# A streaming encoder step on eight cores: the last merge and the last two gate-up products move from GpSimd to VectorE, and the Silu table load moves behind a bank copy

## The chip, the cores and the metric

The program runs on the 8 cores of one Trainium2 chip, the same instructions on each core. A time is device microseconds (us) of the slowest core. A core has TensorE for matrix products, VectorE and ScalarE for elementwise work, GpSimd as a third elementwise engine that reads and writes only the on-chip buffer, and SyncE, which here issues the transfers. Each engine works through its own queue in order; semaphores order the engines among each other.

## The reference

One layer of a hybrid encoder, on 1024 prompt frames and 8 decode streams of 16 frames, all in float32:

```
xn = rmsnorm(x)
h, B, C, q, k, v, g_conv, g_attn = split(xn @ w_in)
y_conv = B * causal_conv3(C * h)
y_attn = sliding_window_attention(q, k, v, sinks)
x = x + (sigmoid(g_conv) * y_conv + sigmoid(g_attn) * y_attn) @ w_out
xf = rmsnorm(x)
y = x + (silu(xf @ w_gate) * (xf @ w_up)) @ w_down
```

It returns y and the new convolution rows, keys and values. The width is 1024, the hidden width of the last two lines 2816, that is 22 tiles of 128.

## The kernel before, in words

**Data.** Each core takes 128 prompt frames and one decode stream of 16, so 144 columns (TC) go through the output projection and the feed-forward part, with the model width on the 128 partitions (8 tiles, KT). Ahead of the columns of its own frames a core keeps a halo for attention and convolution, so the mixing part has 146 columns (MC).

**Units.** All weights come as one stream of 63 units of 1 MB: a unit is 128 x 2048, two 128-column tiles over the whole depth. Units 0 to 21 are the keys, queries, values and the four products of the convolution branch, 22 to 25 (`ga`) the attention gate, 26 to 29 (`out`) the output projection, 30 to 51 (`ffn`) one gate tile and one up tile each, 52 to 62 (`down`) the down projection. SyncE loads them in order into five raw buffers; the load of unit n waits until VectorE has split unit n - 5.

**Two-part products.** From unit 6 on, operands are split: a high part rounded to the float32r type and a low part that is the rest. ScalarE rounds a weight unit (L573), three units ahead; VectorE subtracts to get the low part (L728), two units ahead. TensorE then runs, for each step over the depth, a pair (`both`): high weights by high and low columns (288 wide, L368), and low weights by high columns (144 wide, L370). ScalarE copies the second half of a bank pair out (`part`, L589), and VectorE adds the first half to it (`whole`, L767). Units n and n + 2 share a bank pair, so unit n + 2 starts when unit n's bank is read.

**Around the merge.** For each `ga` unit ScalarE takes the tanh of the gate, VectorE multiplies it into the attention output (L818, semaphore `gate_used`), GpSimd adds the convolution branch in two instructions, for the 16 decode columns and the 128 own ones of two tiles (L297, L298), ScalarE rounds the sum (`merged_high`, L638) and VectorE subtracts (`merged_low`, L850). So pair i, two of the eight tiles, is ready for the output projection. The high and low steps of pair i run in the turn of the next unit; those of the last pair stand ahead of everything else in unit 26's turn on ScalarE, and behind unit 28's weight split on VectorE. TensorE runs units 26 and 27 together, in three cuts over the depth: steps 0 to 3 of both units, then 4 and 5, then 6 and 7, which need the last pair. When such a unit is done VectorE adds the residual (L825, L827), ScalarE scales and rounds (L622) and squares (L624), and VectorE subtracts (L844).

**Around the second norm.** Units 30 and 31 run together too, in the cuts 0 to 5 and 6 and 7, with the sums of squares of units 28 and 29 between them. ScalarE takes the root (L629) and, with a one-column Silu into a spare buffer (L631), has the Silu table loaded; then it copies unit 30's bank (L589). VectorE takes the reciprocal (L834).

**Gate-up.** For tile f, GpSimd multiplies the two halves of `whole` with the reciprocal root (`gu`, L306), ScalarE takes the Silu of the first half (`glu`, L642), GpSimd multiplies it with the second half (`hid`, L312). For each two tiles ScalarE rounds them (L645), and VectorE subtracts (`hidden_lo`, L855). TensorE's first down tile takes the hidden tiles in order, 22 pairs, and waits at every second pair for `hid_lo`.

**Down.** The eight down tiles run over 22 pairs each; ScalarE copies (L721), VectorE adds twice (L941, L943), SyncE stores.

The order on each engine is written out by hand: one loop over the units on each engine, with `split_at`, `between` and `read` in a fixed order in each turn.

Of the kernel before, what the change touches and what calls it, by code (L numbers as in the profile page):

```python
# [19 lines left out]
ALU = mybir.AluOpType  # L20
# [4 lines left out]
P = 128  # L25
# [6 lines left out]
FT = D_FF // P  # L32
# [103 lines left out]
def build(nc, io):  # L136
    ctx = ExitStack()
    with ctx:  # L138
# [6 lines left out]
        def overlay(*groups):  # L145

            out, top = [], 0
            for group in groups:
                with ExitStack() as inner:
# [60 lines left out]
                                                                 sem("gate_used"), sem("tails_done"))  # L210
        merged_ready, merged_hi, merged_lo = sem("merged_ready"), sem("merged_hi"), sem("merged_lo")
        residual, x2_hi, x2_lo = sem("residual"), sem("x2_hi"), sem("x2_lo")
        x2_sq_done, ss2_done, root2_done, rms2_done = sem("x2_sq_done"), sem("ss2_done"), sem("root2_done"), sem("rms2_done")
        gu_ready, silu_done, hid_ready, hid_hi, hid_lo = (sem("gu_ready"), sem("silu_done"), sem("hid_ready"), sem("hid_hi"),
                                                          sem("hid_lo"))
        down_done, y_part_ready, y_ready = sem("down_done"), sem("y_part_ready"), sem("y_ready")
        stored = sem("stored")
# [55 lines left out]
        def _(gp):  # L273
# [19 lines left out]

            for i in range(PAIRS):
                gp.wait_ge(gate_used, PAIRS + i + 1)
                m, o_p, c = (b[:, 2 * i:2 * i + 2, :] for b in (merged, o, conv))
                gp.tensor_tensor(m[:, :, 0:DEC_T], o_p[:, :, 0:DEC_T], c[:, :, 0:DEC_T], ALU.add)  # L297
                gp.tensor_tensor(m[:, :, DEC_T:], o_p[:, :, OWN0:], c[:, :, OWN0:], ALU.add).then_inc(merged_ready, 1)  # L298

            for f in range(FT):  # L300
                if f == 0:
                    gp.wait_ge(rms2_done, 1)
                gp.wait_ge(bank_read, BANK_READS[U_FFN + f])
                if f >= 2:
                    gp.wait_ge(hid_ready, f - 1)  # L305
                gp.tensor_tensor(gu[:, f % 2], whole[:, f % 2, :, 0:TC],  # L306
                                 rms2[:, :].unsqueeze(1).broadcast_to([P, 2, TC]), ALU.mult).then_inc(gu_ready, 1)
                gp.wait_ge(gu_ready, f + 1)
                gp.wait_ge(silu_done, f + 1)  # L309
                if f >= 4 and f % 2 == 0:  # L310
                    gp.wait_ge(hid_lo, f // 2 - 1)
                gp.tensor_tensor(hid[:, f % 4, :], silu[:, f % 2, :], gu[:, f % 2, 1, :], ALU.mult).then_inc(hid_ready, 1)  # L312
# [253 lines left out]
        def _(act):  # L566
# [24 lines left out]
            def read(n):  # L591
# [33 lines left out]
                elif kind == "ffn":  # L625
                    f = n - U_FFN
                    if f == 0:
                        act.wait_ge(ss2_done, 1)
                        act.activation(root2[:, :], banks[:, 7, 0:TC], ACT.Sqrt, bias=eps[:, :], scale=1.0 / D)\  # L629
                            .then_inc(root2_done, 1)  # L630
                        act.activation(spare[:, 2:3], eps[:, :], ACT.Silu)  # L631
                    low_part(n, TC)
                    if f:
                        glu(f - 1)
# [5 lines left out]
            def glu(f):  # L640
                act.wait_ge(gu_ready, f + 1)
                act.activation(silu[:, f % 2, :], gu[:, f % 2, 0, :], ACT.Silu).then_inc(silu_done, 1)  # L642
                if f % 2:
                    act.wait_ge(hid_ready, f + 1)
                    act.activation(hid_parts[:, f - 1:f + 1, 0, :], hid[:, f % 4 - 1:f % 4 + 1, :], ACT.Copy).then_inc(hid_hi, 1)  # L645
# [54 lines left out]
            for n in range(U_DOWN):  # L700
                if n == U_OUT:
                    merged_high(PAIRS - 1)
                for m in split_at(n, SLOTS - 1):
# [20 lines left out]
        def _(dve):  # L724
# [44 lines left out]
            def read(n):  # L769
# [40 lines left out]
                elif kind == "ga":  # L810
                    i, g = n - U_GA, gate_number(n)
                    add_parts(n, w, MC)
                    if i:
# [4 lines left out]
                    dve.scalar_tensor_tensor(out=o_p, in0=gate[:, g % 2], scalar=1.0, in1=o_p, op0=ALU.add, op1=ALU.mult)\  # L818
                        .then_inc(gate_used, 1)
                elif kind == "out":  # L820
                    i = n - U_OUT
# [8 lines left out]
                elif kind == "ffn":  # L830
# [4 lines left out]
                    if f >= 2:  # L835
                        dve.wait_ge(gu_ready, f - 1)
                    add_parts(n, w[:, :, 0:TC], TC)
                    if f >= 3 and f % 2:
                        hidden_lo((f - 3) // 2)

            def x2_low(i):
# [4 lines left out]
                ins.then_inc(x2_lo, 1)  # L846

            def merged_low(i):
                dve.wait_ge(merged_hi, i + 1)
                dve.tensor_tensor(merged_parts[:, 2 * i:2 * i + 2, 1, :], merged[:, 2 * i:2 * i + 2, :],  # L850
                                  merged_parts[:, 2 * i:2 * i + 2, 0, :].bitcast(F32), ALU.subtract).then_inc(merged_lo, 1)

            def hidden_lo(i):
# [60 lines left out]
            for n in range(U_DOWN):  # L914
                for m in split_at(n, SLOTS - 2):
                    split_lo(m)
                if n == U_OUT:
                    merged_low(PAIRS - 1)
                if U_OUT < n < U_FFN:
# [13 lines left out]
                between(2 * n + 1)  # L933
            hidden_lo(FT // 2 - 1)
            for n in range(U_DOWN, UNITS):
# [110 lines left out]
```

## Time and profile before

| | |
|---|---|
| three runs | 312.07, 319.71, 322.13 us; median 319.71 |
| profiled execution | 310.73 us |
| its slowest core, core 2 | span 309.0 us from first to last instruction |
| the other cores | 305.6 to 307.4 us |
| mean granted TensorE clock | 0.976 on core 2, 0.983 to 0.994 on the others |
| busy on core 2 | TensorE 288.0 us, VectorE 226.7, ScalarE 171.4, GpSimd 77.4 |
| moved | 68.75 MB, 223 GB/s on average |

The span is told for the slowest core. Busy times of different engines overlap, so they don't add up to the span; a wait costs time only where the engine that sets the end waits. The granted clock is a share of full speed: 1.00 is 2.4 GHz, 0.50 is 1.2 GHz.

### The profile page before, as it was taken

The page shows a single profiled execution, that of the slowest core. Times are in us where ns is not written, and L with a number is a line of the kernel's source. Part 1 is how long each engine was busy: PE and PEld are TensorE (multiplying, and loading weights), DVE is VectorE, ACT ScalarE, POOL GpSimd, SP SyncE. Part 2 cuts the span into 40 slices and gives each one's busy share as a digit, 9 for nine tenths or more (in the row PEclk, how much of TensorE's full clock was granted, in tenths as well). Part 3 has the DMA queues.
Part 4 walks back from the last instruction along what each step waited for, and adds up shares of the span by engine and source line. Part 5 has one row for each costly group of instructions (what it writes and reads, how often), then busy time and mean ns, then how long its engine had stood idle before and what let it go on. Part 6 is the DMA issues. An engine that isn't in the chain of part 4 may idle for free. (4 is left out here: it accounts for less than half of the span.)

```text
span 309.0 us, 5530 instructions; the slowest of 8 cores (305.6 to 309.0 us)
## 1 busy us (share of the span) xinstructions
PE 288.0 (93%) x2274; PEld 273.8 (89%) x2274; DVE 226.7 (73%) x280; ACT 171.4 (55%) x257; POOL 77.4 (25%) x67
## 2 busy tenths in 40 slices
PE   0889978899999999999989989999999999899996
PEld 0669967698989898989879989999999999899995
DVE  0276099999897988896769765968787787697631
ACT  1203332765667386947658666757575757665500
POOL 1100000000000000003730036777778685300000
PEclk9988899899999999999998999999999999999999
DMA  6999761974757756566674738494959596789100
GB/s 132 263 319 311 264 256 41 347 219 164 243 216 248 235 199 215 194 212 222 249 274 140 269 136 290 188 333 176 338 189 332 206 325 216 274 258 348 30 12 19
DMA packets 12690, 68.75 MB, mean 223 GB/s; under 512 B 1892, under 2 KB 3704, under 8 KB 4728
## 3 DMA queue, kind: packets, MB, share of 16 engines
q1 hardware_dynamic: 12664, 68.39, 64.4%
q8 instruction: 18, 0.29, 0.4%
q14 instruction: 8, 0.07, 0.1%
HBM read 67.49 MB, written 0.90 MB: 221 GB/s over the span
## 5 line engine op out<-in xcount | busy, mean ns | idle before, releaser
L728 DVE TENSOR_TENSOR w_parts<-raw,w_parts 128x2048 fp32r<-128x2048 f32 x57 | 134.9, 2372 | 0.0
L573 ACT ACTIVATE w_parts<-raw 128x2048 fp32r<-128x2048 f32 x57 | 108.9, 1912 | 11.2 <-PE banks L370 6.5
L368 PE MATMUL banks<-x_parts,w_parts 128*128 128x288 f32 x352 | 87.5, 343 | 1.0 <-DVE whole L767 0.9
L368 PE MATMUL banks<-xn_parts,w_parts 128*128 128x292 f32 x320 | 82.0, 347 | 1.0 <-DVE q_raw L780 0.9
L370 PE MATMUL banks<-x_parts,w_parts 128*128 128x144 f32 x352 | 80.9, 230 | 0.0
L370 PE MATMUL banks<-xn_parts,w_parts 128*128 128x146 f32 x320 | 74.0, 231 | 0.0
L368 PEld LDWEIGHTS banks<-x_parts,w_parts 128*128 128x128 f32 x352 | 66.3, 188 | 1.5 <-issue 1.2
L370 PEld LDWEIGHTS banks<-x_parts,w_parts 128*128 128x128 f32 x352 | 67.5, 192 | 0.0
L368 PEld LDWEIGHTS banks<-xn_parts,w_parts 128*128 128x128 f32 x320 | 60.8, 190 | 4.2 <-issue 3.6
L370 PEld LDWEIGHTS banks<-xn_parts,w_parts 128*128 128x128 f32 x320 | 61.9, 193 | 0.1
L368 PE MATMUL banks<-hid_parts,w_parts 128*128 128x288 f32 x176 | 43.1, 340 | 1.2 <-DVE hid_parts L855 1.2
L306 POOL TENSOR_TENSOR gu<-whole,rms 128x288 f32<-128x288 f32 x22 | 37.6, 1710 | 23.7 <-DVE whole L767 23.3
L297 POOL TENSOR_TENSOR merged<-o,conv 128x32 f32<-128x32 f32 x4 | 8.9, 2232 | 131.2 <-DVE o L818 131.2
L370 PE MATMUL banks<-hid_parts,w_parts 128*128 128x144 f32 x176 | 40.3, 229 | 0.0
L368 PEld LDWEIGHTS banks<-hid_parts,w_parts 128*128 128x128 f32 x176 | 33.1, 188 | 1.3 <-DVE hid_parts L855 1.3
L370 PEld LDWEIGHTS banks<-hid_parts,w_parts 128*128 128x128 f32 x176 | 33.7, 191 | 0.0
L767 DVE TENSOR_TENSOR whole<-banks,part 128x288 f32<-128x288 f32 (+1 forms) x38 | 17.3, 454 | 22.1 <-ACT part L589 22.1
L312 POOL TENSOR_TENSOR hid<-silu,gu 128x144 f32<-128x144 f32 x22 | 25.8, 1172 | 21.5 <-ACT silu L642 10.2
L368 PE MATMUL banks<-merged_parts,w_parts 128*128 128x288 f32 x64 | 17.9, 366 | 2.3 <-DVE merged_parts L850 1.5
L360 PEld LDWEIGHTS banks<-xw,raw 128*128 128x128 f32 x128 | 18.8, 213 | 0.5
L360 PE MATMUL banks<-xw,raw 128*128 128x146 f32 x128 | 18.9, 312 | 0.0
L348 PE MATMUL banks<-xw,raw 128*128 128x274 f32 x32 | 10.2, 479 | 7.9 <-DMA raw<-in_w 7.9
(126 smaller groups left out, 275.8 us busy)
## 6 DMA issues: line engine op xcount, KB each, us to landing
raw<-in_w SPq DMA_DIRECT2D x62, 1024.0 KB, 6.4
x<-in_x SPq DMA_DIRECT2D x4, 274.0 KB, 7.8
raw<-in_w SPq DMA_DIRECT2D x4, 256.0 KB, 9.4
out_y<-y SPq DMA_DIRECT2D x8, 72.0 KB, 2.1
keys_s<-in_cache_k SPq DMA_DIRECT2D x1, 128.0 KB
cache_v<-in_cache_v SPq DMA_DIRECT2D x1, 128.0 KB
out_k_own<-keys SPq DMA_DIRECT2D x1, 128.0 KB, 7.2
out_v_own<-v SPq DMA_DIRECT2D x1, 128.0 KB, 5.2
```

The lines of the kernel that those rows point to most:

```text
L297: gp.tensor_tensor(m[:, :, 0:DEC_T], o_p[:, :, 0:DEC_T], c[:, :, 0:DEC_T], ALU.add)
L306: gp.tensor_tensor(gu[:, f % 2], whole[:, f % 2, :, 0:TC], rms2[:, :].unsqueeze(1).broadcast_to([P, 2, TC]), ALU.mult).then_inc(gu_ready, 1)
L312: gp.tensor_tensor(hid[:, f % 4, :], silu[:, f % 2, :], gu[:, f % 2, 1, :], ALU.mult).then_inc(hid_ready, 1)
L348: mm = pe.matmul(pair(U_K)[:, t, 0:XC], block_of(U_K, 2 * k + t), xw[:, k, :], start=(k == 0), stop=(k == KT - 1))
L360: mm = pe.matmul(pair(n)[:, t, 0:MC], block_of(n, KT * t + k), xw[:, k, S0:], start=(k == 0), stop=(k == KT - 1))
L368: pe.matmul(out[:, 0:2 * width], block_of(n, i, 0), parts[:, k, :, :].rearrange("p e c -> p (e c)"), start=first, stop=last, skip_group_ch ...
L370: return pe.matmul(out[:, 0:width], block_of(n, i, 1), parts[:, k, 0, :], start=False, stop=last, skip_group_check=True)
L573: act.activation(w_parts[:, m % SLOTS, 0, :], raw[:, n % RAW, :], ACT.Copy).then_inc(w_hi, 1)
L728: dve.tensor_tensor(w_parts[:, m % SLOTS, 1, :], raw[:, n % RAW, :], w_parts[:, m % SLOTS, 0, :].bitcast(F32), ALU.subtract).then_inc(w_lo, 1)
L767: dve.tensor_tensor(out, pair(n)[:, :, 0:cols], part[:, n % 2, :, 0:cols], ALU.add).then_inc(bank_read, 1)
```

## The change

Three edits. The last pair's merge (both adds, the rounding, the subtraction) is done by VectorE in one block, `last_merge`, right behind the last gate product and so ahead of unit 28's weight split; ScalarE's and VectorE's steps for it at the head of unit 26 are gone. The Silu table load goes behind unit 30's bank copy on ScalarE. For the hidden tiles 20 and 21 VectorE does the multiplication with the reciprocal root (for tile 21 in two halves, the gate half first), the product with the Silu, the rounding copy and the subtraction, `last_tile`; GpSimd ends with tile 19. `last_tile(20)` stands ahead of `hidden_lo` for tiles 18 and 19.

```diff
@@ -209,10 +209,12 @@
         u_ready, conv_step, gate_ready, gate_used, tails_done = (sem("u_ready"), sem("conv_step"), sem("gate_ready"),
                                                                  sem("gate_used"), sem("tails_done"))
         merged_ready, merged_hi, merged_lo = sem("merged_ready"), sem("merged_hi"), sem("merged_lo")
+        last_merged, last_high = sem("last_merged"), sem("last_high")
         residual, x2_hi, x2_lo = sem("residual"), sem("x2_hi"), sem("x2_lo")
         x2_sq_done, ss2_done, root2_done, rms2_done = sem("x2_sq_done"), sem("ss2_done"), sem("root2_done"), sem("rms2_done")
         gu_ready, silu_done, hid_ready, hid_hi, hid_lo = (sem("gu_ready"), sem("silu_done"), sem("hid_ready"), sem("hid_hi"),
                                                           sem("hid_lo"))
+        last_gu, last_hid, last_hid_hi = sem("last_gu"), sem("last_hid"), sem("last_hid_hi")
         down_done, y_part_ready, y_ready = sem("down_done"), sem("y_part_ready"), sem("y_ready")
         stored = sem("stored")
 
@@ -291,13 +293,13 @@
             gp.tensor_copy(x_own[:, :, 0:DEC_T], x[:, :, S0:S0 + DEC_T])
             gp.tensor_copy(x_own[:, :, DEC_T:], x[:, :, S0 + OWN0:]).then_inc(x_own_ready, 1)
 
-            for i in range(PAIRS):
+            for i in range(PAIRS - 1):
                 gp.wait_ge(gate_used, PAIRS + i + 1)
                 m, o_p, c = (b[:, 2 * i:2 * i + 2, :] for b in (merged, o, conv))
                 gp.tensor_tensor(m[:, :, 0:DEC_T], o_p[:, :, 0:DEC_T], c[:, :, 0:DEC_T], ALU.add)
                 gp.tensor_tensor(m[:, :, DEC_T:], o_p[:, :, OWN0:], c[:, :, OWN0:], ALU.add).then_inc(merged_ready, 1)
 
-            for f in range(FT):
+            for f in range(FT - 2):
                 if f == 0:
                     gp.wait_ge(rms2_done, 1)
                 gp.wait_ge(bank_read, BANK_READS[U_FFN + f])
@@ -628,8 +630,9 @@
                         act.wait_ge(ss2_done, 1)
                         act.activation(root2[:, :], banks[:, 7, 0:TC], ACT.Sqrt, bias=eps[:, :], scale=1.0 / D)\
                             .then_inc(root2_done, 1)
+                    low_part(n, TC)
+                    if f == 0:
                         act.activation(spare[:, 2:3], eps[:, :], ACT.Silu)
-                    low_part(n, TC)
                     if f:
                         glu(f - 1)
 
@@ -638,9 +641,13 @@
                 act.activation(merged_parts[:, 2 * i:2 * i + 2, 0, :], merged[:, 2 * i:2 * i + 2, :], ACT.Copy).then_inc(merged_hi, 1)
 
             def glu(f):
-                act.wait_ge(gu_ready, f + 1)
+                if f < FT - 2:
+                    act.wait_ge(gu_ready, f + 1)
+                else:
+                    act.wait_ge(hid_ready, f - 1)
+                    act.wait_ge(last_gu, f - (FT - 2) + 1)
                 act.activation(silu[:, f % 2, :], gu[:, f % 2, 0, :], ACT.Silu).then_inc(silu_done, 1)
-                if f % 2:
+                if f % 2 and f < FT - 1:
                     act.wait_ge(hid_ready, f + 1)
                     act.activation(hid_parts[:, f - 1:f + 1, 0, :], hid[:, f % 4 - 1:f % 4 + 1, :], ACT.Copy).then_inc(hid_hi, 1)
 
@@ -698,8 +705,6 @@
                                        ACT.Copy, scale=0.5).then_inc(o_ready, 1)
 
             for n in range(U_DOWN):
-                if n == U_OUT:
-                    merged_high(PAIRS - 1)
                 for m in split_at(n, SLOTS - 1):
                     split_hi(m)
                 between(2 * n)
@@ -817,6 +822,8 @@
                     o_p, c = o[:, 2 * i:2 * i + 2, :], conv[:, 2 * i:2 * i + 2, :]
                     dve.scalar_tensor_tensor(out=o_p, in0=gate[:, g % 2], scalar=1.0, in1=o_p, op0=ALU.add, op1=ALU.mult)\
                         .then_inc(gate_used, 1)
+                    if i == PAIRS - 1:
+                        last_merge()
                 elif kind == "out":
                     i = n - U_OUT
                     t = 2 * i
@@ -835,6 +842,17 @@
                     if f >= 2:
                         dve.wait_ge(gu_ready, f - 1)
                     add_parts(n, w[:, :, 0:TC], TC)
+                    if f == FT - 2:
+                        dve.wait_ge(bank_read, BANK_READS[n])
+                        dve.wait_ge(hid_ready, f - 1)
+                        dve.tensor_tensor(gu[:, f % 2], w[:, :, 0:TC], rms2[:, :].unsqueeze(1).broadcast_to([P, 2, TC]),
+                                          ALU.mult).then_inc(last_gu, 1)
+                    if f == FT - 1:
+                        dve.wait_ge(bank_read, BANK_READS[n])
+                        dve.wait_ge(hid_ready, f - 1)
+                        for e in range(2):
+                            dve.tensor_tensor(gu[:, f % 2, e, :], w[:, e, 0:TC], rms2[:, :], ALU.mult).then_inc(last_gu, 1)
+                        last_tile(f - 1)
                     if f >= 3 and f % 2:
                         hidden_lo((f - 3) // 2)
 
@@ -845,10 +863,37 @@
                                                    in1=x2_parts[:, k, 0, :].bitcast(F32), op0=ALU.mult, op1=ALU.subtract)
                 ins.then_inc(x2_lo, 1)
 
+            def last_merge():
+
+                t = 2 * (PAIRS - 1)
+                m, o_p, c = (b[:, t:t + 2, :] for b in (merged, o, conv))
+                high, low = merged_parts[:, t:t + 2, 0, :], merged_parts[:, t:t + 2, 1, :]
+                dve.wait_ge(gate_used, 2 * PAIRS)
+                dve.tensor_tensor(m[:, :, 0:DEC_T], o_p[:, :, 0:DEC_T], c[:, :, 0:DEC_T], ALU.add).then_inc(last_merged, 1)
+                dve.tensor_tensor(m[:, :, DEC_T:], o_p[:, :, OWN0:], c[:, :, OWN0:], ALU.add).then_inc(last_merged, 1)
+                dve.wait_ge(last_merged, 2)
+                dve.tensor_copy(high, m).then_inc(last_high, 1)
+                dve.wait_ge(last_high, 1)
+                dve.tensor_tensor(low, m, high.bitcast(F32), ALU.subtract).then_inc(merged_lo, 1)
+
             def merged_low(i):
                 dve.wait_ge(merged_hi, i + 1)
                 dve.tensor_tensor(merged_parts[:, 2 * i:2 * i + 2, 1, :], merged[:, 2 * i:2 * i + 2, :],
                                   merged_parts[:, 2 * i:2 * i + 2, 0, :].bitcast(F32), ALU.subtract).then_inc(merged_lo, 1)
+
+            def last_tile(f):
+
+                e = f - (FT - 2)
+                dve.wait_ge(silu_done, f + 1)
+                dve.wait_ge(last_gu, 1 + 2 * e)
+                dve.wait_ge(hid_hi, FT // 2 - 2)
+                dve.tensor_tensor(hid[:, f % 4, :], silu[:, f % 2, :], gu[:, f % 2, 1, :], ALU.mult).then_inc(last_hid, 1)
+                dve.wait_ge(last_hid, e + 1)
+                dve.tensor_copy(hid_parts[:, f, 0, :], hid[:, f % 4, :]).then_inc(last_hid_hi, 1)
+                dve.wait_ge(last_hid_hi, e + 1)
+                ins = dve.tensor_tensor(hid_parts[:, f, 1, :], hid[:, f % 4, :], hid_parts[:, f, 0, :].bitcast(F32), ALU.subtract)
+                if e:
+                    ins.then_inc(hid_lo, 1)
 
             def hidden_lo(i):
                 dve.wait_ge(hid_hi, i + 1)
@@ -914,8 +959,6 @@
             for n in range(U_DOWN):
                 for m in split_at(n, SLOTS - 2):
                     split_lo(m)
-                if n == U_OUT:
-                    merged_low(PAIRS - 1)
                 if U_OUT < n < U_FFN:
                     x2_low(n - 1 - U_OUT)
                 between(2 * n)
@@ -931,7 +974,7 @@
                     dve.tensor_tensor(xn_parts[:, :, 1, :], x[:, :, S0:], xn_parts[:, :, 0, :].bitcast(F32), ALU.subtract)\
                         .then_inc(xn_lo, 1)
                 between(2 * n + 1)
-            hidden_lo(FT // 2 - 1)
+            last_tile(FT - 1)
             for n in range(U_DOWN, UNITS):
                 for m in split_at(n, SLOTS - 2):
                     split_lo(m)
```

## Rows read from the trace of the kernel before

**Rows 1.** Timeline of TensorE around the merge: start us, us, engine, line, operation, idle before.
```profile
154.07 0.37 PE L368 MATMUL banks<-merged_parts,w_parts 128*128 128x288 f32 x1 [0.75 <-DVE whole L767]
...
157.77 0.34 PE L368 MATMUL banks<-merged_parts,w_parts 128*128 128x288 f32 x1
...
159.72 0.40 PE L368 MATMUL banks<-merged_parts,w_parts 128*128 128x288 f32 x1 [1.54 <-DVE merged_parts L850]
...
162.16 0.54 PE L368 MATMUL banks<-merged_parts,w_parts 128*128 128x288 f32 x1
...
164.77 0.34 PE L368 MATMUL banks<-merged_parts,w_parts 128*128 128x288 f32 x1
```

**Rows 2.** Timeline of ScalarE, VectorE and TensorE at the head of the gate-up stage.
```profile
179.55 1.28 ACT L631 ACT_TABLE_LOAD   x1
...
180.95 0.39 ACT L589 ACTIVATE part<-banks 128x288 f32<-128x288 f32 x1
...
179.56 1.05 DVE L834 RECIPROCAL rms<-root 128x144 f32<-128x144 f32 x1 [2.69 <-ACT root L629]
181.38 0.46 DVE L767 TENSOR_TENSOR whole<-banks,part 128x288 f32<-128x288 f32 x1 [0.76 <-ACT part L589]
...
179.82 0.23 PE L370 MATMUL banks<-x_parts,w_parts 128*128 128x144 f32 x1
...
181.98 0.37 PE L368 MATMUL banks<-x_parts,w_parts 128*128 128x288 f32 x1 [0.95 <-DVE whole L767]
```

**Rows 3.** Timeline of TensorE, VectorE and GpSimd at the start of the down projection.
```profile
261.52 0.34 PE L368 MATMUL banks<-hid_parts,w_parts 128*128 128x288 f32 x1
...
266.15 0.34 PE L368 MATMUL banks<-hid_parts,w_parts 128*128 128x288 f32 x1
...
267.71 0.40 PE L368 MATMUL banks<-hid_parts,w_parts 128*128 128x288 f32 x1 [1.15 <-DVE hid_parts L855]
...
260.69 0.45 DVE L767 TENSOR_TENSOR whole<-banks,part 128x288 f32<-128x288 f32 x1
...
263.81 0.46 DVE L767 TENSOR_TENSOR whole<-banks,part 128x288 f32<-128x288 f32 x1 [0.47 <-ACT part L589]
...
259.52 1.60 POOL L312 TENSOR_TENSOR hid<-silu,gu 128x144 f32<-128x144 f32 x1 [0.90 <-ACT silu L642]
```

**Rows 4.** Stretches: us, busy by engine, then clock, DMA, GB/s. Cores 2, 0, 2.
```profile
161.20:164.60 3.40, 3.40 (x17) 3.40 (x17) 3.37 (x6) 3.39 (x6) 0.00 (x0) 0.50 0.24 99
...
161.00:165.00 4.00, 4.00 (x34) 4.00 (x35) 3.97 (x6) 3.69 (x8) 0.00 (x0) 1.00 0.05 20
...
20.00:22.00 2.00, 2.00 (x15) 1.94 (x14) 1.14 (x1) 0.49 (x1) 0.00 (x0) 0.81 0.95 300
```

**Rows 5.** Timeline of VectorE, GpSimd and ScalarE around the merge and behind it.
```profile
155.24 0.46 DVE L818 SCALAR_TENSOR_TENSOR o<-gate,o 128x292 f32<-128x292 f32 x1
155.62 2.29 DVE L728 TENSOR_TENSOR w_parts<-raw,w_parts 128x2048 fp32r<-128x2048 f32 x1
...
160.95 0.46 DVE L825 TENSOR_TENSOR whole<-banks,x_own 128x288 f32<-128x288 f32 x1 [1.29 <-PE banks L370]
161.44 0.46 DVE L827 TENSOR_TENSOR x<-banks,whole 128x288 f32<-128x288 f32 x1
...
155.78 2.23 POOL L297 TENSOR_TENSOR merged<-o,conv 128x32 f32<-128x32 f32 x1 [1.42 <-DVE o L818]
...
174.23 1.91 ACT L573 ACTIVATE w_parts<-raw 128x2048 fp32r<-128x2048 f32 x1
```

**Rows 6.** Groups of VectorE by line and shape: count, busy us, mean ns, idle before.
```profile
L876 DVE SCALAR_TENSOR_TENSOR q_s<-q_raw,small,q_root 128x32 f32<-128x32 f32 x4 | 1.0, 246 | 0.0
...
L792 DVE COPY tails<-u 128x4 f32<-128x4 f32 x4 | 0.7, 170 | 0.1
...
L943 DVE TENSOR_TENSOR y<-y,x 128x144 f32<-128x144 f32 x8 | 2.5, 309 | 0.3
```

**Rows 7.** DMA issues of the page: count, KB each, median us from issue to landing.
```profile
raw<-in_w SPq DMA_DIRECT2D x62, 1024.0 KB, 6.4
```

## The prediction, made before the changed kernel was run

> **What bounds the kernel now.** I read the page first: TensorE works in nearly all of the span, and the chain that ended last is its products with short pieces of other engines between them. So time comes only out of TensorE's idle time or out of its clock, and the other engines matter where they make it wait. Next I read the waits of TensorE, then the timeline at each wait that the change can reach. There are three, on every core and with nearly the same length. Before the output projection's products of the last pair TensorE is idle for 1.54 us until the low half of the merge is there [rows 1]. At the head of the gate-up stage it is idle for 0.95 us until unit 30's bank is read [rows 2]. In the first down tile it is idle for 1.15 us until the last hidden pair is split [rows 3]. Last I read the granted clock by stretches. Behind the first of these waits it stood at 0.50, the level of 1.2 GHz, for 3.4 us on the slowest core, core 2; cores 1, 4, 5 and 7 show such a stretch too, core 0 (its row is here), 3 and 6 do not [rows 4].
>
> **The merge.** Before, the last product with the gate starts on VectorE at 155.24; GpSimd's two adds follow, ScalarE rounds, VectorE subtracts, and TensorE starts at 159.72, where its own turn was one pair (0.24 us) behind 157.77, at 158.01 [rows 1, 5]. GpSimd's 128x32 add takes 2.23 us, and VectorE's 2.29 us weight split lies over it [rows 5]. After, all four steps stand on VectorE behind the gate product, ahead of that split. Prices: a 128x32 instruction of VectorE takes 0.246 us [rows 6]; a 128x292 one 0.46 us, so 0.43 for 128x256 as an estimate; the subtraction 0.46; a dependent instruction starts 0.03 to 0.04 behind the end of the last one (160.95 + 0.46 against 161.44) [rows 5]. The trace has no rounding copy of this size on VectorE: below, a 128x4 copy takes 0.170 us, above, a two-operand instruction of the same width 0.46 [rows 5, 6]; I take 0.42, as nothing near shows a copy at twice the rate. Sum: 155.70 + 0.04 + 0.25 + 0.43 + 0.04 + 0.42 + 0.04 + 0.46 = 157.4, between 157.1 and 157.45 by the ends. TensorE's turn is 158.01, so that wait goes whole: 1.71 us.
>
> What stands behind it on VectorE: the split of unit 28 goes from 155.62 to 157.3, and ends at 159.6 instead of 157.9. TensorE needs it at unit 28, near 160.5, so it is covered by 0.9 us. Its end also lets SyncE issue the load of unit 33, 1.7 us later than now; a load lands 6.4 us behind its issue [rows 7], at 166.0, and is rounded by ScalarE now at 174.23, then some 3 us earlier [rows 5]: 5 us to spare. VectorE's sum for unit 26 is next; TensorE ends that unit at about 159.2, and the split ends at 159.6, less 0.08 of overlap. So the sum starts at 159.5, unit 26's bank is free 0.49 + 0.46 later, and unit 28 starts at about 160.5 instead of 162.16 [rows 1, 5]. The term is 1.66 us; 2.2 us if nothing were late, 0 if the VectorE steps took as long as GpSimd's. ScalarE loses its wait for GpSimd there; nobody waits for what it then does early.
>
> **The clock.** From 162.16 to 164.77 TensorE runs six pairs in 2.61 us, which at 0.244 take 1.46 [rows 1]: 1.15 us. What it did before the clock fell was to idle for 0.75 and 1.54 us within 6 us; behind the single waits of 0.95 and 1.15 us the same view shows 1.00 on all eight cores. With the 1.54 gone I take the full 1.15; the ends are 0 and 1.15.
>
> **The Silu table.** Now the table load starts on ScalarE at 179.55, the bank copy follows at 180.95, VectorE's sum at 181.38, and TensorE at 181.98 [rows 2]. Unit 30's last product ends at 179.82 + 0.23 = 180.05, so the copy goes at 180.09 and ends at 180.48; VectorE is in its reciprocal until 179.56 + 1.05 = 180.61. The sum starts at 180.55 (with the overlap of 0.08) and not at 181.38: 0.83 us. Behind the copy: load until 181.78, the one-column Silu, the weight rounding (1.9 us) from 181.9, and unit 31's copy at 183.7, its sum at 184.14, bank free at 184.6. TensorE, started at 181.15, needs that bank 16 pairs later, at 185.1. Covered by 0.4 us; this is the nearest cover in the change. Ends: 0 and 0.95.
>
> The trace has 1.40 us from the start of the load to the bank copy behind it, the one-column Silu included [rows 2]. The Trainium skill, ScalarE: Activation LUTs, section What ACT_TABLE_LOAD costs, gives 1283 ns for the load, as here, and a drain of about 1380 ns more. By that, unit 31's copy would come 1.4 us later, TensorE would wait 1.0 us at unit 33, and the sum of the whole change would be 3.3 instead of 4.26 us. That drain does not show in the rows, and the row decides.
>
> **The last two products.** On VectorE tile 20's product goes behind the sum at 260.69, from 261.19 for 0.45; the split of unit 53 shifts by 0.4 and ends at 263.84. TensorE needs it at pair 16, at 265.4 (261.52 plus 16 pairs of 0.2437, by 19 pairs to 266.15) [rows 3]. Unit 51's sum keeps its 263.81, as it waits for ScalarE. Behind it, with 0.31 us for 128x144 [rows 6] and starts 0.23 apart where nothing depends (the same overlap of 0.08): two products 264.31 to 264.84, tile 20's product to 265.07, copy to 265.40, subtraction to 265.75; then, now behind these, the low half of tiles 18 and 19 to 266.13; then tile 21: product to 266.35, copy to 266.68, subtraction to 267.03. TensorE's pair 18 has its turn at 265.90 and starts at 266.19; pair 20 starts at 267.09 instead of 267.71. The term is 0.62 us. Copies between 0.170 and 0.31 make it 0.6 to 0.9. The split of unit 54 starts at 266.95 and ends at 269.2; TensorE needs it 12 pairs on, at 270.0.
>
> The new waits of VectorE for GpSimd's tiles 18 and 19 cost nothing: 19, the later, ends at 259.52 + 1.60 = 261.12, and VectorE asks for it at 264.3 [rows 3].
>
> **Sum.** 1.66 + 1.15 + 0.83 + 0.62 = 4.26 us off core 2. Its span goes from 309.0 to 304.7. Core 6, the next with 307.4, had no slow stretch; there unit 28 waits for a bank free at 161.44 + 0.46, so it gains 1.45 + 0.83 + 0.62 = 2.9, to 304.5, and core 2 or its like still ends last. The profiled execution took 310.73, 1.73 us around its span; it becomes **306.5 us**, 1.4% less. The runs shown lie above the profiled execution: fastest 312.07, median 319.71. The gain is the same few us on each base, so against the median it would read 315.4.
>
> **Rivals.**
> 1. *The clock falls all the same.* The idle of 0.75 us for unit 25's bank at 154.07 stays [rows 1], and unit 28 waits some 0.4 us. For it: five of eight cores fell in this place. Against it: single waits elsewhere left 1.00. Gain 3.1: 307.6.
> 2. *GpSimd is locked out at the end.* Tile 19's product ends at 261.12, and VectorE's new product starts at 261.19 with a split right behind. Its 1.60 us lie under a split already [rows 3]. If it slips past 261.19 it may end only behind the next split, about 264.2: unit 51's copy and sum, and all behind it, come 3.0 us later, and TensorE starts pair 20 at 270.1, 2.4 later than now. The rest gains 3.6; together 1.2: 309.5.
> 3. *The merge is not quicker on VectorE.* If the 128x32 add is slow for its shape and not for the split over it, the four steps end near 159.3, and unit 26's sum is late by what TensorE wins. Gain 1.45: 309.3. Against it: 0.246 us for that width on VectorE [rows 6].
> 4. *Slower: the granted clock of a long dense stretch.* Near the span's start the clock stood at 0.81 in eight rows of 2 us in a row, from 18 to 34 us, with TensorE busy in most of them [rows 4]. If denser work brought that level in the gate-up stage (80 us), each us there would cost 0.235, up to 19 us: 325. It decides from 18 us on, where it eats 4.26. Against it: the gate-up stage is as dense already, at 1.00 on all cores.
> 5. *The load holds ScalarE for longer behind a copy.* If another 1.40 us, what now lies from load to copy [rows 2], stood ahead of unit 31's copy, unit 33 would wait 1.0 us. Gain 3.3: 307.5. Against it: load and copy follow each other without such a gap now.
>
> **How the numbers follow.** Forecast 0.60; rival 1 0.16; 2 0.08; 3 0.06; 4 0.04; 5 0.06. Every wait closed whole would give 2.2 + 1.15 + 0.95 + 1.3 = 5.6, or 305.1; with some 0.3% between executions that is 304. Rivals 1, 2, 3 and 5 end at 309.5. The upper end must also hold the higher base of the runs shown: 319.71 less rival 1's 3.1 is 316.6. Range 304 to 316.5. Two per cent, about what a measurement of this kernel can tell from no change, is 6.2 us, more than all the waits together; faster by that 0.12, for what the trace of one execution hides on other bases, slower 0.04 by rival 4, within 0.84.
>
> **What would show it.** TensorE's wait for the low half of the merge is gone, with that half done near 157.4 and no stretch at 0.50 behind it. ScalarE's order becomes root, bank copy, table load, and TensorE's wait at unit 32 falls from 0.95 to about 0.1. In the first down tile two waits, about 0.3 before pair 18 and 0.4 before pair 20. Wrong would be a new wait at unit 28 over 1 us, a wait at unit 33, GpSimd's tile 19 ending behind VectorE's next split, or a clock below 1.00 in the gate-up stage.

## The result and the profile after

The changed kernel's runs have a median of 308.82 us (308.44 to 320.85), those of the kernel before, with one more run, 315.89 us (311.29 to 322.13). In some runs of either kernel one die's cores have a lower clock and end near 320 us; the ratio leaves those out. It is 0.990, with a 95% interval from 0.986 to 0.993: about 3.1 us less, between 2.1 and 4.2. The profiled execution took 308.58 us, with the slowest core, now core 3, at a span of 306.8.

The slowest core is not a good place to see a few us, because the time at which a core reaches the merge differs from core to core and from execution to execution: the last gate product starts between 151.9 and 155.2 us before, between 152.7 and 156.0 after. So all readings below count from that product's start on the same core. From there to the start of TensorE's last product it was before 149.35 to 149.5 us on the three cores without the stretch at half clock (granted clock 0.50, 1.2 GHz), 150.4 to 150.5 on the five with it; after, it is 147.42 to 147.51 on all eight. The edits are worth 2.0 or 3.0 us, by core.

The three waits went as meant. VectorE's timeline around the merge, core 3 of the changed kernel (start us, us, line, operation):

```profile
155.97 0.46 DVE L823 SCALAR_TENSOR_TENSOR o<-gate,o 128x292 f32<-128x292 f32 x1
156.46 0.19 DVE L872 TENSOR_TENSOR merged<-o,conv 128x32 f32<-128x32 f32 x1
156.57 0.42 DVE L873 TENSOR_TENSOR merged<-o,conv 128x256 f32<-128x256 f32 x1
157.03 0.31 DVE L875 CAST merged_parts<-merged 128x288 fp32r<-128x288 f32 x1
157.37 0.46 DVE L877 TENSOR_TENSOR merged_parts<-merged,merged_parts 128x288 fp32r<-128x288 f32 x1
157.75 2.29 DVE L733 TENSOR_TENSOR w_parts<-raw,w_parts 128x2048 fp32r<-128x2048 f32 x1
159.95 0.45 DVE L832 TENSOR_TENSOR whole<-banks,x_own 128x288 f32<-128x288 f32 x1
```

From the start of the gate product to the end of the low half it is 1.86 us, where it was 4.42, from 155.24 [rows 5] to the end of this row (before, core 2):

```profile
159.20 0.46 DVE L850 TENSOR_TENSOR merged_parts<-merged,merged_parts 128x288 fp32r<-128x288 f32 x1 [1.30 <-ACT merged_parts L638]
```

The 128x32 add that took GpSimd 2.23 us [rows 5] takes VectorE 0.19. The split and unit 26's sum stand close behind, as they were expected to. TensorE's timeline, same core:

```profile
161.04 0.37 PE L370 MATMUL banks<-merged_parts,w_parts 128*128 128x288 f32 x1 [0.19 <-DVE x L834]
...
179.12 0.37 PE L370 MATMUL banks<-x_parts,w_parts 128*128 128x288 f32 x1
...
190.75 0.34 PE L370 MATMUL banks<-x_parts,w_parts 128*128 128x288 f32 x1
...
191.51 0.37 PE L370 MATMUL banks<-x_parts,w_parts 128*128 128x288 f32 x1 [0.35 <-DVE whole L772]
...
223.06 0.34 PE L370 MATMUL banks<-x_parts,w_parts 128*128 128x288 f32 x1
...
224.22 0.37 PE L370 MATMUL banks<-x_parts,w_parts 128*128 128x288 f32 x1 [0.76 <-DVE whole L772]
...
264.68 0.40 PE L370 MATMUL banks<-hid_parts,w_parts 128*128 128x288 f32 x1
...
265.51 0.40 PE L370 MATMUL banks<-hid_parts,w_parts 128*128 128x288 f32 x1
```

The wait of 1.54 us before the last pair is gone, unit 28 (161.04) starts 5.07 us behind the gate product instead of 6.92, and unit 32 (179.12) waits 0.25 us beyond its turn instead of 1.1 [rows 1, 2]. In the first down tile two short waits (at 264.68 and 265.51) stand where one of 1.15 us stood [rows 3]. But there are two new rows, at 191.51 and 224.22: TensorE waits inside the gate-up stage for a sum of VectorE, and such rows stand on all eight cores. Around the second one, ScalarE, GpSimd and VectorE of the same core show this:

```profile
213.91 0.33 ACT L649 ACTIVATE silu<-gu 128x144 f32<-128x144 f32 x1 [0.27 <-POOL gu L308]
...
211.14 2.73 POOL L308 TENSOR_TENSOR gu<-whole,rms 128x288 f32<-128x288 f32 x1
214.72 2.40 POOL L314 TENSOR_TENSOR hid<-silu,gu 128x144 f32<-128x144 f32 x1 [0.85 <-POOL gu L308]
217.09 2.86 POOL L308 TENSOR_TENSOR gu<-whole,rms 128x288 f32<-128x288 f32 x1
...
214.48 2.28 DVE L733 TENSOR_TENSOR w_parts<-raw,w_parts 128x2048 fp32r<-128x2048 f32 x1
```

Tile 8's Silu starts at 213.91; its product on GpSimd starts 0.81 us later. Every other product of that line, in both kernels and on all cores, starts 0.44 to 0.48 us behind its Silu. Those 0.35 us put it behind the start of VectorE's next weight split, and instead of 0.5 us it takes 2.40, until the split is over.

The same marks on all cores, in us behind the last gate product, with two distances inside the stage (VectorE's sums of units 30 and 34, and of 38 and 42):

| kernel, cores | first gate-up product | unit 32 | 30 to 34 | 38 to 42 | first down product | last product |
|---|---|---|---|---|---|---|
| before, 3 without half clock | 15.6 | 25.7 | 15.4 | 16.0 | 105.3 | 149.4 |
| before, 5 with it | 16.85 | 26.75 | 15.4 | 16.0 | 106.3 | 150.45 |
| after, all 8 | 13.9 | 23.1 | 16.1 | 16.7 | 104.1 | 147.45 |
| after, as forecast for core 2 | 14.0 | 23.1 | | | 102.6 | 146.2 |

Up to unit 32 the forecast holds: 3.6 us gained on a core with half clock. Between unit 32 and the first down product 1.4 us of it are lost.

### The profile page after: what moved, and what is told of

It reads as the page before. It is cut to its first block and busy times, and to the rows that moved or that the text cites. A ratio compares the mean times of both kernels' runs of the same rounds, so it can differ in the third digit from the quotient of the medians.

```text
span 306.8 us, 5535 instructions; the slowest of 8 cores (303.5 to 306.8 us)
## 1 busy us (share of the span) xinstructions
PE 284.4 (93%) x2274; PEld 269.9 (88%) x2274; DVE 228.9 (75%) x291; ACT 170.7 (56%) x255; POOL 70.8 (23%) x61
## 5 line engine op out<-in xcount | busy, mean ns | idle before, releaser
L370 PE MATMUL banks<-xn_parts,w_parts 128*128 128x292 f32 x320 | 81.1, 344 | 0.2 <-DVE hbuf L772 0.2
L370 PEld LDWEIGHTS banks<-xn_parts,w_parts 128*128 128x128 f32 x320 | 60.1, 188 | 2.9 <-issue 2.1
L372 PEld LDWEIGHTS banks<-xn_parts,w_parts 128*128 128x128 f32 x320 | 61.1, 191 | 0.1
L308 POOL TENSOR_TENSOR gu<-whole,rms 128x288 f32<-128x288 f32 x20 | 36.2, 1812 | 24.4 <-DVE whole L772 24.0
L299 POOL TENSOR_TENSOR merged<-o,conv 128x32 f32<-128x32 f32 x3 | 6.7, 2233 | 129.3 <-DVE o L823 129.3
L314 POOL TENSOR_TENSOR hid<-silu,gu 128x144 f32<-128x144 f32 x20 | 23.5, 1174 | 21.1 <-ACT silu L649 9.9
L350 PEld LDWEIGHTS banks<-xw,raw 128*128 128x128 f32 x32 | 6.9, 223 | 13.7 <-DMA raw<-in_w 12.2
L362 PEld LDWEIGHTS banks<-xw,raw 128*128 128x128 f32 x128 | 16.3, 189 | 1.7 <-DMA raw<-in_w 1.4
L591 ACT ACTIVATE part<-banks 128x288 f32<-128x288 f32 (+1 forms) x42 | 16.9, 402 | 1.5 <-PE banks L372 1.5
```

Source lines behind the costliest of these rows:

```text
L308: gp.tensor_tensor(gu[:, f % 2], whole[:, f % 2, :, 0:TC], rms2[:, :].unsqueeze(1).broadcast_to([P, 2, TC]), ALU.mult).then_inc(gu_ready, 1)
L350: mm = pe.matmul(pair(U_K)[:, t, 0:XC], block_of(U_K, 2 * k + t), xw[:, k, :], start=(k == 0), stop=(k == KT - 1))
L362: mm = pe.matmul(pair(n)[:, t, 0:MC], block_of(n, KT * t + k), xw[:, k, S0:], start=(k == 0), stop=(k == KT - 1))
L370: pe.matmul(out[:, 0:2 * width], block_of(n, i, 0), parts[:, k, :, :].rearrange("p e c -> p (e c)"), start=first, stop=last, skip_group_ch ...
L372: return pe.matmul(out[:, 0:width], block_of(n, i, 1), parts[:, k, 0, :], start=False, stop=last, skip_group_check=True)
L591: act.activation(part[:, n % 2, :, 0:cols], pair(n)[:, :, cols:2 * cols], ACT.Copy).then_inc(part_ready, 1)
```

## The experiments

The first four ask what each edit is worth alone, and what makes tile 8 late. The shortest whole times of the first three (308.79, 309.73 and 310.21 us, and 308.78 of the kernel before in the same series) lie too close together to tell that; the distances from the last gate product tell it.

**The merge alone** (e1_merge): the two other edits are undone.

```diff
-            for f in range(FT - 2):
+            for f in range(FT):
...
-                    low_part(n, TC)
-                    if f == 0:
                         act.activation(spare[:, 2:3], eps[:, :], ACT.Silu)
+                    low_part(n, TC)
...
-            last_tile(FT - 1)
+            hidden_lo(FT // 2 - 1)
```

> The merge edit alone, the other two as before. Measure: from the start of the last gate product on VectorE to the start of TensorE's last pair; before it is 149.4 us on cores without the stretch at half clock, 150.4 on cores with it; with all three edits it is 147.45 on all eight. Theory (the gate-up stage has a pace of its own, set by ScalarE, GpSimd and VectorE, and GpSimd's product of tile 8 comes 0.35 us late because of its place in GpSimd's shorter program): unit 28 starts 1.75 us earlier, no core shows half clock, VectorE's sums of units 30 and 34 are 15.42 apart as before, the product of tile 8 starts 0.81 behind its Silu, which costs 0.75; in all 148.4 us. Rival (the prediction: TensorE sets the pace of that stage, and the late product comes from the phase of the whole change): 147.7 us, tile 8 at 0.46.

The first gate-up product comes at 13.9 us, 1.75 earlier than on a core without half clock before, and no core shows half clock. The sums of units 30 and 34 are 15.4 apart, those of 38 and 42 16.7, and tile 8's product starts 0.79 behind its Silu. Last product 148.34 to 148.44 us: the theory's number.

**The Silu load alone** (e2_silu), in the kernel before:

```diff
                     if f == 0:
...
-                        act.activation(spare[:, 2:3], eps[:, :], ACT.Silu)
                     low_part(n, TC)
+                    if f == 0:
+                        act.activation(spare[:, 2:3], eps[:, :], ACT.Silu)
```

> The move of the Silu load alone. Theory: TensorE starts unit 32 about 0.86 us earlier behind the last gate product, but VectorE's sums of units 30 and 34 are 16.1 apart instead of 15.42, so 149.2 us of 149.4 are left on cores without half clock; tile 8 at 0.46, as GpSimd's program is that of before; half clock on about half of the cores. Rival (the gain at the head is kept): 148.6 us.

On the seven cores without half clock unit 32 starts at 24.85 to 24.9 us instead of 25.7, the sums of units 30 and 34 are 16.1 apart instead of 15.4, and the last product is at 149.2 to 149.33 instead of 149.35 to 149.5. So 0.84 us are gained and 0.7 given back within four units. One core of eight had half clock, fewer than expected.

**The last two products alone** (e3_tail), with the merge on GpSimd and the Silu load ahead of the copy:

```diff
-            for f in range(FT):
+            for f in range(FT - 2):
...
+                    if f == FT - 1:
...
+                        for e in range(2):
+                            dve.tensor_tensor(gu[:, f % 2, e, :], w[:, e, 0:TC], rms2[:, :], ALU.mult).then_inc(last_gu, 1)
+                        last_tile(f - 1)
```

> Only the last two products on VectorE. Both theories: TensorE's lost time in the first down tile falls from 1.32 to 0.44 us, so 148.5 us on cores without half clock; the prediction's own step had 0.62, so 148.8. Tile 8 at 0.46, half clock behind the merge on about half of the cores, as the wait of 1.5 us is there.

148.56 to 148.63 us on the three cores without half clock, 149.58 to 149.71 on the five with it: 0.8 us. The prediction had 0.62. Nothing else moves.

**Three instructions more on GpSimd** (e5_pad), in the changed kernel:

```diff
+            gp.wait_ge(gate_used, 2 * PAIRS)
+            for j in range(2):
+                gp.memset(pad[:, j:j + 1], 0.0)
             for f in range(FT - 2):
```

> The changed kernel with three instructions put into GpSimd's program where those of the last merge stood: a wait that is long fulfilled and two memsets of one unused column. Theory (place in the program): tile 8's product starts 0.46 behind its Silu again, VectorE's sums of units 38 and 42 are 15.97 apart instead of 16.72, and the measure falls from 147.45 to 146.7 us. Rival (phase of the stage, or the time at which it starts): 0.81 and 147.45 stay.

Tile 8's product is back at its place, on all cores; ScalarE and GpSimd of the slowest core, core 2:

```profile
213.84 0.33 ACT L653 ACTIVATE silu<-gu 128x144 f32<-128x144 f32 x1 [0.29 <-POOL gu L312]
...
214.30 0.54 POOL L318 TENSOR_TENSOR hid<-silu,gu 128x144 f32<-128x144 f32 x1 [0.49 <-POOL gu L312]
```

0.46 us behind the Silu, 0.54 us long, against 0.81 and 2.40 in the changed kernel. The sums of units 38 and 42 are 15.97 apart, the last product is at 146.68 to 146.74 us, and the ratio to the kernel before is 0.988, from 0.985 to 0.992. Work that computes nothing gains 0.75 us.

**The same three at the end** (e7_pad_end) asks whether their number or their place counts:

```diff
                 gp.tensor_tensor(hid[:, f % 4, :], silu[:, f % 2, :], gu[:, f % 2, 1, :], ALU.mult).then_inc(hid_ready, 1)
+            gp.wait_ge(gate_used, 2 * PAIRS)
+            for j in range(2):
+                gp.memset(pad[:, j:j + 1], 0.0)
```

> The changed kernel with the same three instructions (a fulfilled wait and two memsets of an unused column) at the end of GpSimd's program instead of ahead of tile 0. Theory (what counts is how many instructions stand ahead of tile 8's product): it stays 0.81 behind its Silu, and from the last gate product to TensorE's last product it takes 147.45 us. Rival (what counts is the length of the whole program, or how the engines' code lies behind one another): 0.46 and 146.7 us.

0.81 or 0.82 us on all cores, 147.40 to 147.49 us: nothing changes. So it is what stands ahead of tile 8 in GpSimd's program.

**The odd tiles' product on VectorE** (e6_odd_gu) asks what paces the gate-up stage. It takes half of the large products off GpSimd:

```diff
-                gp.tensor_tensor(gu[:, f % 2], whole[:, f % 2, :, 0:TC],
+                if f % 2 == 0:
...
+                    gp.tensor_tensor(gu[:, f % 2], whole[:, f % 2, :, 0:TC],
...
                     add_parts(n, w[:, :, 0:TC], TC)
+                    if f % 2 and f < FT - 1:
...
+                        dve.tensor_tensor(gu[:, 1], w[:, :, 0:TC], rms2[:, :].unsqueeze(1).broadcast_to([P, 2, TC]),
+                                          ALU.mult).then_inc(odd_gu, 1)
```

> The changed kernel, and for the odd tiles 1 to 19 the product with the reciprocal root goes from GpSimd to VectorE too, right behind the unit's sum; GpSimd keeps the even ones and all products with the Silu. Theory (the loop over ScalarE, GpSimd and VectorE paces the gate-up stage, because GpSimd's products lie still under VectorE's weight splits): four units take 15.7 us, TensorE's 64 pairs of 0.2455, instead of 15.97, the first four no more than that instead of 16.11, and from the last gate product to TensorE's last product it takes 145.0 to 146.0 us instead of 147.45. Rival (the stage is bound by TensorE or the loads): 15.97 stays, and at most the 0.75 us of the late product of tile 8 goes, 146.7 us.

The sums of units 30 and 34 are 13.7 apart, and from unit 38 on four units take 15.79 us; the last product is at 144.81 to 144.88 us on all eight cores, 2.6 earlier than in the changed kernel, 0.2 below the lower end of the theory's span. GpSimd's groups by line and shape (count, busy us, mean ns, idle before), of the slowest core of the changed kernel and then of this one:

```profile
L308 POOL TENSOR_TENSOR gu<-whole,rms 128x288 f32<-128x288 f32 x20 | 36.2, 1812 | 24.4 <-DVE whole L772 24.0
L314 POOL TENSOR_TENSOR hid<-silu,gu 128x144 f32<-128x144 f32 x20 | 23.5, 1174 | 21.1 <-ACT silu L649 9.9 <-issue 8.8 <-POOL gu L308 2.3
```

```profile
L310 POOL TENSOR_TENSOR gu<-whole,rms 128x288 f32<-128x288 f32 x10 | 27.7, 2774 | 24.2 <-DVE whole L776 24.0
L318 POOL TENSOR_TENSOR hid<-silu,gu 128x144 f32<-128x144 f32 x20 | 10.9, 545 | 37.9 <-ACT silu L653 32.7 <-POOL gu L310 5.3
```

The ten large products that are left still lie under a split (2.77 us each), but the small ones now fall between the splits: 0.55 us instead of 1.17. And TensorE, in the list of its waits, has one wait for the sums of VectorE left, the one at unit 27, and none in the first down tile:

```profile
PE banks L374 <- DVE whole L776: 0.7, 1, 0.7
```

In the changed kernel that list has

```profile
PE banks L370 <- DVE whole L772: 1.9, 3, 0.8
```

By this distance the kernel is ahead of all others so far, on every core. Its two shortest runs took 304.43 and 304.56 us, the shortest of the kernel before 312.52; these are too few for an interval. **A second run of it** (e8_odd_gu_timed, the same code) was to give one:

> The same kernel as e6_odd_gu (all three edits, and the odd tiles' product with the reciprocal root on VectorE), for an interval against the kernel before. Theory (the 2.6 us that this gains behind the last gate product come whole on each core): 144.9 us from the last gate product to TensorE's last product, against 149.4 to 150.4 before, so 4.5 to 5.5 us, a ratio near 0.983. Rival (part of it is given back in front of or behind this stretch): a ratio near 0.99, as of the three edits alone.

The shortest of its eight runs took 306.99 us, the other seven 316.52 to 320.14, the shortest of the kernel before 309.20. That gives no interval, and the ratio stays open. On six cores of its profile the distance to the last product is 144.82 to 144.88 us, as in e6_odd_gu; on the other two, at a mean granted clock of 0.90, it is 148.9 and 149.0.

**The Silu load back in its old place, in that kernel** (e9_odd_gu_old_silu), tests the reading of the loss:

```diff
-                    low_part(n, TC)
-                    if f == 0:
                         act.activation(spare[:, 2:3], eps[:, :], ACT.Silu)
+                    low_part(n, TC)
```

> e6_odd_gu with the Silu load in its old place ahead of the bank copy. Theory (the gain at the head of the gate-up stage was given back because ScalarE, GpSimd and VectorE paced that stage, and is kept where TensorE does): unit 32 starts 0.83 us later, and so does TensorE's last product, 145.7 us behind the last gate product instead of 144.85. Rival (the head's gain is worth little in any case): 144.9 to 145.1 us, as e2_silu showed 0.17 for the same edit.

Unit 32 starts at 23.95 to 24.01 us, 0.86 later than in e6_odd_gu, and the last product at 145.69 to 145.74, also 0.86 later. The same edit is worth 0.15 us in the kernel before and 0.86 where TensorE paces the stage.

## Why the prediction was wrong, step by step

**The base, first of all.** The sum was put on the profiled execution and gave 306.5 us as the point. Held against the median of the runs that was shown, 319.71 (315.89 with the run added), this point speaks of 3 to 4 per cent, and 1.0 was measured. The text knew that these bases lie 9 us apart and even named 315.4 as the number for the other one; the point should have been told as a difference of 4.26 us, or put on the base on which the kernel is timed. The measured 308.82 us lies in the range.

**The size: the step that failed is the one on the Silu table.** It followed the covers behind the moved load only to unit 33, found 0.4 us to spare, and let the gain pass to the end, as if TensorE paced the gate-up stage. It does not: before, four units take 15.97 us by VectorE's sums, where TensorE alone needs 15.79 (e6_odd_gu). TensorE can't run ahead of ScalarE, GpSimd and VectorE by more than the bank pairs allow, so what it gains at the stage's head it loses where the slower loop comes due: at unit 35, for the bank of unit 33 (the row at 191.51 above). The loop itself lost 0.7 us in its first four units. By the rows this is tile 1's large product on GpSimd: it came behind a split before, and now lies under one. The first row is of the kernel before (core 2), the others of the changed kernel (core 3):

```profile
187.12 0.75 POOL L306 TENSOR_TENSOR gu<-whole,rms 128x288 f32<-128x288 f32 x1
...
182.52 2.59 DVE L733 TENSOR_TENSOR w_parts<-raw,w_parts 128x2048 fp32r<-128x2048 f32 x1
...
182.92 2.79 POOL L308 TENSOR_TENSOR gu<-whole,rms 128x288 f32<-128x288 f32 x1
```

On core 3 of e2_silu, counted from the last gate product, tile 1's product starts 2.1 us earlier than on core 3 before, takes 2.80 us instead of 0.74, and ends only 0.07 us earlier. The signs were in the trace before (core 2, groups by line and shape): GpSimd's large product has a mean of 1.7 us where 0.75 is its shortest, and ScalarE waits 20.5 us for its small ones.

```profile
L306 POOL TENSOR_TENSOR gu<-whole,rms 128x288 f32<-128x288 f32 x22 | 37.6, 1710 | 23.7 <-DVE whole L767 23.3
...
L645 ACT ACTIVATE hid_parts<-hid 128x288 fp32r<-128x288 f32 x11 | 4.9, 445 | 20.5 <-POOL hid L312 20.5
```

A look at the rhythm of VectorE's sums over the stage, 15.97 against 64 pairs, would have shown it. Term by the prediction: 0.83; measured: 0.15 (e2_silu).

**A term that was not there.** The late product of tile 8, 0.75 us (e5_pad). Its place lies in the edit of the merge, by the three instructions it takes off GpSimd's program ahead of the gate-up stage (e1_merge has it, e2_silu and e3_tail do not). Nothing in the trace before gave it away; the general warning, rival 2, was that a GpSimd product may slip behind VectorE's next split for want of less than 0.1 us. It was looked for at tile 19, which had 0.05 us to spare and held, and it happened at tile 8.

**The merge.** Right in kind: the four steps took 1.40 us behind the gate product instead of the forecast 1.7, since the rounding copy (0.31 for 0.42) and the small add (0.19 for 0.25) are quicker than assumed and the second add starts 0.08 us before the first ends; unit 28 starts 1.85 us earlier than on core 2 before, instead of 1.66, and 1.75 earlier than on core 6, which kept full clock there, instead of 1.45. The covers of the split and of the load of unit 33 held.

**The clock.** Right in kind: with the wait of 1.5 us in place, 11 of 24 core executions fell to half clock behind it (before 5, e2_silu 1, e3_tail 5); without it none of 48 (after, e1_merge, e5_pad, e6_odd_gu, e7_pad_end, e9_odd_gu_old_silu), and the single idle of 0.75 us that stays did no harm. So rival 1 falls. In size it is 1.05 us at the last product instead of 1.15, and it counts only where the slowest core is one that fell. That the clock falls for the wait is shown by its absence; why it falls on some cores alone is open.

**The tail.** Right in kind, 0.80 for 0.62: two waits of 0.16 and 0.29 us beyond TensorE's turn instead of 0.3 and 0.4, again mostly for the quicker rounding copies (0.23 for 0.30).

**Sum, by what was measured:** 2.8 for merge and clock on a core that fell (unit 32 at 24.0 us in e1_merge, at 26.75 before), 0.15 for the load, 0.8 for the tail, less 0.75 for tile 8: 3.0, and the distance to the last product fell by 3.0. The load and tile 8 together are the 1.4 us that the table shows as lost.

Rival 3 falls by the 0.19 us of the small add. Rival 4 falls: the gate-up stage stands at 1.00 in the changed kernel. Rival 5 falls as well: the load started at 178.50, the one-column Silu at 179.80 and the weight rounding at 179.91, with no further time between them.

```profile
178.07 0.41 ACT L591 ACTIVATE part<-banks 128x288 f32<-128x288 f32 x1 [0.55 <-PE banks L372]
178.50 1.28 ACT L635 ACT_TABLE_LOAD   x1
179.80 0.20 ACT L635 ACTIVATE spare<-eps 128x1 f32<-128x1 f32 x1
179.91 1.91 ACT L575 ACTIVATE w_parts<-raw 128x2048 fp32r<-128x2048 f32 x1
```

(ScalarE's timeline of core 3, changed kernel.)

## What to carry to other kernels

Before a gain at the head of a stage is counted, look whether the engine that gains it also sets the stage's pace: take one recurring row of each engine over some periods, and compare the distance with the engine's own work. Where two engines that block each other share a stage, a start that moves by some tenths of a us can turn a short product into one as long as the other engine's; moving such products away pays more than moving their start. And a forecast of a small gain is told as a difference, on the same core from the same mark.

## What the runs showed of the hardware

A GpSimd product that runs beside VectorE's split of two operands lasts until the split is over: 128x144 takes 0.5 us alone and 1.6 to 2.4 beside it, by how early in the split it starts, 128x288 0.75 and 2.7 to 2.9, and the split gets longer by 0.2 to 0.6 us at times (2.46 to 2.84 instead of 2.28, changed kernel, core 3). The Trainium skill, GPSIMD Engine Reference, section Specifications, says that GpSimd shares its interfaces to the on-chip buffer with VectorE, and that VectorE's instructions with two such inputs contend with it; the trace agrees.

VectorE's rounding copy from float32 to float32r takes 0.31 us for 288 columns and 0.23 for 144, where the two-operand instructions take 0.46 and 0.31: 144 columns more cost 0.08 us in the copy and 0.15 in the others. The Trainium skill, VectorE: DVE Perf Modes, section Mode 2×_2P, states twice the rate for one-source instructions between places of the on-chip buffer, in float32 too; the trace agrees, and the prediction took the slower price.

One GpSimd instruction started 0.35 us late on all eight cores in the profiles of the changed kernel, e1_merge and e7_pad_end, and on none of before, e2_silu, e3_tail and e5_pad; whether it did depended on the instructions ahead of it in GpSimd's program. The DMA records of these traces have something that goes with it: a transfer of 8 KB on queue 14, of the kind `instruction`, starts 3.2 to 5.2 us behind the start of tile 8's product on all cores where that is late, and 2.5 to 3.9 us ahead of it on all where it is not. As it also moves between the changed kernel and e5_pad, which differ in GpSimd's program alone, it belongs to that program. So the late product stands close to a place where GpSimd's program is loaded; that the loading makes it late is not shown, as the transfer starts behind the late product.
